# Three output tiles instead of two at the entry of a squared-ReLU MLP, with the third one in the small PSUM banks

### Which function is being tuned?

```python
hp = rmsnorm(xp, norm_mlp_w[i]) * (1.0 + cf_p) + sf_p      # cf, sf, gf: ada_modulation
xp = xp + gf_p * sq_relu_mlp(hp, mlp_w1[i], mlp_w2[i])

def rmsnorm(x, w):
    xf = x.astype(jnp.float32)
    xf = xf * lax.rsqrt(jnp.mean(xf * xf, axis=-1, keepdims=True) + EPS)
    return xf.astype(x.dtype) * w

def sq_relu_mlp(h, w1, w2):                    # w1: 1024 x 4096, w2: 4096 x 1024
    return jnp.square(jax.nn.relu(h @ w1)) @ w2
```

### What does the change do?

Tiles 0, 1 and 2 are multiplied piece by piece. Tile 2 uses PM[0] for the first part of the tokens, PM[1] for the second and PM[0] again for the third, after ScalarE has emptied it. ScalarE evicts the third tile to `acc32`: its first part behind the norm's sixteenth piece, the others after the evictions of tiles 0 and 1. Tile 3 is then multiplied whole into PA[1], and the first two modulation steps follow it. The weights are fetched in the new order. The diff, cut to its core:

```diff
+        third = (PM[0], PM[1], PM[0])
...
                 for pc in range(16):
                     fetch(w1[i, pc])
-                    if i < 3:
+                    if i < 3 and pc == 1:
+                        ada(i + 1, 0)
+                    if i < 3 and pc:
                         ada(i + 1, pc)
...
+            def first_three(i, wv, wv1):
+
+                q = nmlp(i)
+                if i % 2 == 0:
+                    pe.wait_ge(S["gcp"], at("gcp", i // 2, 2))
+                for r in range(3):
+                    cols, _, width = part_of(r)
+                    outs = (PA[0][:, cols], PA[1][:, cols], third[r][:, 0:width])
+                    for turn in ((0, 1, 2),) if r < 2 else ((0,), (1,), (2,)):
+                        for k in range(8):
+                            if 0 in turn:
+                                pe.wait_ge(S["hT"], at("hT", q, 8 * r + k))
+                            for o in turn:
+                                if (o, r, k) == (2, 2, 0):
+                                    pe.wait_ge(S["rt3"], at("rt3", i, 0))
+                                w = wv[:, k, o * 128:(o + 1) * 128] if o < 2 else wv1[:, k, 0:128]
+                                ins = mm(outs[o], w, hT[:, k, cols], k == 0, k == 7)
+                        if turn[-1] == 2:
+                            ins.then_inc(S["m1"], tick("m1", i, "third", r))
+                        else:
+                            ins.then_inc(S["m1"], tick("m1", i, turn[0]))
+                    if r == 0:
+                        norm_stats(q, 2)
+
             def mlp(i):
                 q = nmlp(i)
...
+                n0, wv0 = weights(8, 256)
+                n1, wv1 = weights(8, 256)
+                first_three(i, wv0, wv1)
+                release(n0, "m1", i, 1)
+                pe.wait_ge(S["rt"], at("rt", i, 1))
+                linear(1, wv1, 128, 8, 0, hT, True, True).then_inc(S["m1"], tick("m1", i, 3))
+                release(n1, "m1", i, 3)
+                if i < 3:
+                    pe.wait_ge(S["mods"], at("mods", i, 1))
+                    pe.wait_ge(S["rt3"], at("rt3", i, 2))
+                    ada(i + 1, 0)
+                    ada(i + 1, 1)
+                for pc in range(2, 16):
                     n, wv = weights(8, 256)
-                    if pc == 0:
-                        first_two(q, wv, opened)
-                    for oo in range(2) if pc else ():
+                    for oo in range(2):
                         ft = pc * 2 + oo
-                        pe.wait_ge(S["rt"], at("rt", i, ft - 2))
+                        pe.wait_ge(S["rt"], at("rt", i, ft - 2 if ft > 4 else 0))
                         linear(ft % 2, wv, oo * 128, 8, 0, hT, True, True).then_inc(S["m1"], tick("m1", i, ft))
...
+                def third_tile(r):
+                    cols, _, width = part_of(r)
+                    act.wait_ge(S["m1"], at("m1", i, "third", r))
+                    act.activation(out=acc32[:, cols], in_=third[r][:, 0:width], func=AF.Relu).then_inc(
+                        S["rt3"], tick("rt3", i, r))
+
+                normed(q, mb, 24, *(((0, 2), (4, 8)) if i % 2 == 0 else ((0, 0), (3, 8))),
+                       lambda p: third_tile(0) if p == 15 else None)
                 for ft in range(32):
-                    act.wait_ge(S["m1"], at("m1", i, ft))
-                    if ft >= 2:
+                    if ft > 2:
                         act.wait_ge(S["h1T"], at("h1T", i, ft - 2))
                     else:
                         act.wait_ge(S["hT"], at("hT", q, 23))
+                    if ft == 2:
+                        third_tile(1)
+                        third_tile(2)
+                        continue
+                    act.wait_ge(S["m1"], at("m1", i, ft))
                     act.activation(out=rt[ft % 2], in_=PA[ft % 2][:, 0:T], func=AF.Relu).then_inc(S["rt"], tick("rt", i, ft))
...
                 for ft in range(32):
-                    dve.wait_ge(S["rt"], at("rt", i, ft))
-                    tt(h1T[:, ft, :], rt[ft % 2], rt[ft % 2], ALU.mult).then_inc(S["h1T"], tick("h1T", i, ft))
+                    if ft == 2:
+                        dve.wait_ge(S["rt3"], at("rt3", i, 2))
+                    else:
+                        dve.wait_ge(S["rt"], at("rt", i, ft))
+                    root = acc32 if ft == 2 else rt[ft % 2]
+                    tt(h1T[:, ft, :], root, root, ALU.mult).then_inc(S["h1T"], tick("h1T", i, ft))
```

More of the change, by code:

```diff
@@ L41 @@
     "scond", "ada_mm", "mods", "sq", "acc", "sq_mm", "sd", "rstd", "tf", "hT",
-    "m1", "rt", "h1T", "m2h", "m2", "x",
+    "m1", "rt", "rt3", "h1T", "m2h", "m2", "x",
     "cdft", "Ya", "Yv", "mid", "mida", "midz", "cosft", "cosa", "ldft", "fTa", "fTv", "fo", "fta",
@@ L567, in mlp @@
                     if i < 3:
-                        if pc == 0:
-                            pe.wait_ge(S["mods"], at("mods", i, 1))
                         ada(i + 1, pc)
@@ L998, in inverse, with normed @@
                     S["rstd"], tick("rstd", q, r))
-            def normed(q, mb, b_off, squares, inverses, ahead_of_last=None):
+            def normed(q, mb, b_off, squares, inverses, behind=None):
                 if q:
@@ L1005, in normed @@
                 for p in range(24):
-                    if p == 16 and ahead_of_last is not None:
-                        ahead_of_last()
                     for r in range(1, 3):
@@ L1016, in normed @@
                                    bias=mb[:, b_off + k, u:u + 1]).then_inc(S["hT"], tick("hT", q, p))
+                    if behind is not None:
+                        behind(p)
             def mlp(i):
@@ L1020, in mlp @@
                 q = nmlp(i)
-                normed(q, mb, 24, *(((0, 2), (4, 8)) if i % 2 == 0 else ((0, 0), (3, 8))))
+                def third_tile(r):
[5 more added lines that the diff above has]
+                       lambda p: third_tile(0) if p == 15 else None)
                 for ft in range(32):
-                    act.wait_ge(S["m1"], at("m1", i, ft))
-                    if ft >= 2:
+                    if ft > 2:
                         act.wait_ge(S["h1T"], at("h1T", i, ft - 2))
@@ L1041, in keep @@
                             S["Ya"], tick("Ya", i, t))
-                normed(q, mods[i % 2], 0, (5, 10), (7, 13), lambda: keep(0, 4))
+                normed(q, mods[i % 2], 0, (5, 10), (7, 13), lambda p: keep(0, 4) if p == 15 else None)
                 keep(4, 10)
```

### Where does the old version spend its time?

How to read it: one execution, slowest core, us unless ns; L and a number is a source line. 1 busy time by engine, 2 the same in 40 slices (tenths; PEclk the granted TensorE clock), 3 DMA queues, 4 the chain that set the end, 5 groups by cost and what they waited for, 6 DMA issues and landing times.

```text
span 2519.3 us, 44759 instructions; the slowest of 8 cores (2509.3 to 2519.3 us)
## 1 busy us (share of the span) xinstructions
PE 2339.4 (93%) x16862; PEld 1296.1 (51%) x16862; DVE 1153.7 (46%) x1549; ACT 1029.2 (41%) x1417; POOL 381.8 (15%) x470
## 2 busy tenths in 40 slices
PE   2999899998999979999999989999999998989998
PEld 1555455544555544555555545555455554545554
DVE  0766388755331145431148726875533114453213
ACT  2766477624220045321046746774232104452101
POOL 1010455200111000111000025540011100000000
PEclk9999999999999989999999998999999998999999
DMA  9383322123666422567642313221356654123333
GB/s 200 71 144 64 80 81 77 60 59 67 117 116 116 80 84 34 101 118 128 134 84 51 58 43 93 86 81 47 59 103 122 116 95 109 18 46 64 59 60 100
DMA packets 71087, 215.87 MB, mean 86 GB/s; under 512 B 7776, under 2 KB 10208, under 8 KB 70880
## 3 DMA queue, kind: packets, MB, share of 16 engines
q0 software_dynamic: 42912, 151.28, 34.6%
q1 hardware_dynamic: 27968, 61.74, 7.1%
HBM read 332.78 MB, written 31.46 MB: 145 GB/s over the span
## 4 chain that ended last, share of the span: by engine, by line
PE 82%; ACT 5%; DVE 5%; issue 4%; DMA 3%; ACTq 0%; DVEq 0%; SPq 0%; POOL 0%; POOLq 0%
PE pa L476 78%; PE pm L476 5%; DMA arena<-xT 2%; DVE arena L1307 2%; DVE arena L1310 2%; ACT arena L1015 1%; ACT arena L1258 1%; DMA arena<-ssd_w_zx 1%; ACT arena L975 1%; ACT arena L1243 0%; ACT arena L994 0%; DVE pm L1310 0%; ACT arena L1161 0%; DVE arena L1438 0%; ACT arena L989 0%
## 5 line engine op out<-in xcount | busy, mean ns | idle before, releaser
L476 PE MATMUL pa<-arena 128*128 128x512 bf16 (+5 forms) x14550 | 2238.5, 314 | 97.5 <-ACT arena L1102 26.3
L476 PEld LDWEIGHTS pa<-arena 128*128 128x128 bf16 (+2 forms) x14550 | 1187.4, 100 | 1065.0 <-issue 252.0
L1310 DVE TENSOR_TENSOR arena<-arena 128x1024 bf16<-128x1024 bf16 (+5 forms) x448 | 401.2, 908 | 440.8 <-ACT arena L1029 369.3
L1307 DVE SCALAR_TENSOR_TENSOR arena<-pa,arena 128x1279 f32<-128x1279 f32 (+3 forms) x164 | 203.5, 1255 | 466.2 <-PE pa L476 435.4
L1029 ACT ACTIVATE arena<-pa 128x1280 f32<-128x1280 f32 x128 | 158.0, 1237 | 392.8 <-PE pa L476 392.8
L982 ACT ACTIVATE arena<-arena 128x1280 bf16<-128x1280 f32 x56 | 71.0, 1268 | 564.2 <-DVE arena L1307 474.5
L476 PE MATMUL pm<-arena 128*128 128x2 bf16 (+4 forms) x2312 | 205.4, 210 | 73.2 <-ACT arena L975 22.3
L403 POOL TENSOR_TENSOR arena<-arena 128x512 bf16<-128x512 bf16 x160 | 208.8, 1308 | 307.6 <-PE pm L476 284.9
L1243 ACT ACTIVATE arena<-pa 128x512 bf16<-128x512 f32 x320 | 189.6, 599 | 123.5 <-PE pa L476 118.8
L1310 DVE TENSOR_TENSOR arena<-pa,arena 128x512 bf16<-128x512 f32 (+4 forms) x308 | 185.6, 614 | 107.2 <-PE pa L476 76.7
L1307 DVE SCALAR_TENSOR_TENSOR arena<-arena 128x512 f32<-128x512 f32 (+4 forms) x294 | 185.9, 689 | 76.4 <-ACT arena L1071 29.6
(11 more groups left out here) (44 smaller groups left out, 319.7 us busy)
## 6 DMA issues: line engine op xcount, KB each, us to landing
arena<-mlp_w POOLq DMA_DIRECT2D x128, 512.0 KB, 6.9
arena<-ada_w POOLq DMA_DIRECT2D x96, 512.0 KB, 5.1
st_out<-arena SPq DMA_DIRECT2D x80, 256.0 KB, 2.1
arena<-ssd_w_zx POOLq DMA_DIRECT2D x32, 512.0 KB, 6.0
arena<-xT SPq DMA_DIRECT2D x16, 640.0 KB, 12.4
arena<-ssd_w_out POOLq DMA_DIRECT2D x16, 512.0 KB, 9.4
arena<-dftA SPq DMA_DIRECT2D x16, 512.0 KB, 7.7
x_spill<-arena SPq DMA_DIRECT2D x8, 640.0 KB, 8.0
```

The source lines that it names most:

```text
L476: return pe.matmul(out, lhsT, rhs, start=start, stop=stop, skip_group_check=True)
L1307: return dve.scalar_tensor_tensor(out=out, in0=in0, scalar=scalar, in1=in1, op0=op0, op1=op1)
L1310: return dve.tensor_tensor(out=out, in0=in0, in1=in1, op=op)
```

### What were the times without the change?

| | |
|---|---|
| timed, median of 3 | 2519.75 us (2519.44 to 2520.02) |
| profiled execution, span of its slowest core (core 7) | 2519.3 us |
| spans of the 8 cores | 2509.3 to 2519.3 us |
| TensorE (PE) busy | 2339.4 us, 93% |
| VectorE (DVE) busy | 1153.7 us, 46% |
| ScalarE (ACT) busy | 1029.2 us, 41% |
| granted TensorE clock, die 0 and die 1 | 0.981 and 0.980 |
| the chain that ended last, by engine | PE 82%, ACT 5%, DVE 5%, issue 4%, DMA 3% |

### What happened to the run time?

New time over old: 0.9974, so close to no change.

The changed kernel takes 2514.48 us, the median of ten runs, against 2520.96 us for ten runs of the kernel before: a ratio of 0.9974, with a 95% interval of 0.9964 to 0.9983, or 6.5 us less. In one experiment, the one with the third multiply unread, most timed executions had two cores at a granted clock of about 0.97, so its argument goes by the stages of the profiled execution and not by the kernel's time.

The account below looks back on a forecast made before the run. Bound by the norm at the four MLP entries, closely followed by TensorE; 4.4 us moved less four costs kept 1.8, 1.3, 1.8 and 1.8 us in layers 0 to 3, 6.7 us in all: 2513.0 us, between 2509.5 and 2517.5 us.

Parts of the forecast that it names:

- The move: At each MLP entry, one of two tiles after the norm, 4.4 us, moves into TensorE's waits for pieces.
- all four costs: At the MLP entries: later statistics 0.3 us, eviction 0.6 us, wait for second eviction 1.2 us, open modulation step 0.5 us.
- the last part's statistics come about 0.3 us later: At the norm's last part, three multiplies per piece delay ScalarE about 0.3 us; 0.8 us in layers 1 and 3.
- the eviction of the third tile's first part costs ScalarE 0.6 us: In ScalarE's gapless stretch of 16 norm pieces, the added eviction costs 0.6 us.
- tile 3 waits for the second eviction: After the norm, the next whole tile waits for the second eviction, not the first: half of 2.37 us, 1.2 us.
- a modulation step comes into the open: The first modulation step, 0.54 us, formerly under the first eviction, stands open in three layers, some 0.5 us.
- behind the entries TensorE runs without gaps, so it reaches the end: After the four MLP entries, TensorE has no gaps, so the entries' 6.7 us gain reaches the kernel's end.
- The strongest way to the other side: Half clock through the first part of all four entries: each loses some 3.4 us, time 2533 us; slower 0.06.

Follow-up runs that it names:

- the one with the third multiply unread: Kernel before with the new weight and modulation order, plus a third multiply per norm piece into the small banks, never evicted or used; ratio 1.0101 (1.0084 to 1.0118).

### Why was the prediction right, and where it was off?

The main cause of the measured outcome is that one of the two output tiles which TensorE multiplied after the norm is now multiplied while it waits for the norm's pieces. That takes one tile, 4.33 us, off the end of each of the four MLP entries; 2.1 to 2.4 us per entry are kept by the medians of the eight cores, 8.9 us in all, and the kernel takes 6.5 us less (ratio 0.9974, 0.9964 to 0.9983). With the new order of weights and modulation alone, and tile 2 multiplied whole after the norm, the kernel took 2519.73 us against 2518.47 us: no gain. With a third multiply added to every piece whose product was dropped, the entries became 0.4 to 0.7 us longer than that, not shorter. So neither the order nor a busier TensorE is the cause.

The forecast was 2513.0 us, 6.7 us less than before, from four entries that keep 1.8, 1.3, 1.8 and 1.8 us. The move gained as forecast, and all four costs showed up. That the measured 2514.48 us lies so close is partly luck, as two steps were off in opposite directions.

The first is the size of the gain at the entries, 8.9 us and not 6.7 us: 2.1, 2.2, 2.1 and 2.4 us. All costs were there, and most were put somewhat too high:

- Forecast: the last part's statistics come about 0.3 us later in layers 0 and 2, 0.8 us in layers 1 and 3. In layers 0 and 2 it was 0.32 us. In layers 1 and 3 it was 0.4 and 0.64 us, the most oversized term. The first pieces did run at half the clock there in the changed kernel too, but then came back to 0.215 us per multiply.
- Forecast: the eviction of the third tile's first part costs ScalarE 0.6 us. The stretch grew by 0.48 us, from 8.19 to 8.67 us: the eviction is 0.57 us long, and the next piece starts 0.48 us after it. With the eviction moved to VectorE the stretch was 8.18 us and the entries were 0.3 to 0.5 us shorter by the medians.
- Forecast: tile 3 waits for the second eviction, 1.2 us. Tile 3 started 1.13 us later behind the first eviction than tile 2 had. When tile 3 was made to wait for the first eviction alone, the entries were 0.9 to 1.0 us shorter, on half of the cores in layer 3, whose other half was held up by a lower clock; the kernel took 2508.13 us.
- Forecast: a modulation step comes into the open, 0.5 us. It was 0.40 us.

These costs against 4.33 us leave 8.0 us in the four entries. Some 0.5 us more are shorter waits of ScalarE for the last multiply of a tile, and the other 0.4 us lie in layers 1 and 3, where some cores of the kernel before had longer entries than others.

The Trainium skill's page "VectorE: DVE Perf Modes", in its section on the TRN2 errata, gives ScalarE's PSUM to SBUF operations 172 cycles plus one per element at 1.2 GHz. For 512 elements that is an estimate of 570 ns, and the 0.57 us of the third tile's eviction in the trace agrees.

The second is the step "behind the entries TensorE runs without gaps, so it reaches the end". About 1.7 of the 8.9 us did not, by the medians: between the entries of layers 2 and 3 the changed kernel took 365.3 us, the kernel before 364.0 us, and between layers 0 and 1 it took 364.5 and 363.8 us. The rest of the way to 6.5 us wasn't traced, as the timed medians are of other executions and of their slowest cores. In layer 3's Fourier mixer 26 multiplies took 7.45 us at a granted clock of 0.78, before 5.76 us at 1.00. In the stage just before them, in which TensorE waits for other engines between short groups of multiplies, the clock was 0.80 after and 0.67 before, and that stage took 25.3 and 25.7 us. So before the change more of the lower clock fell into that stage, where 2.3 us more of TensorE's work cost 0.4 us, and after it into the burst, where it is paid in full. The prediction left out that these stretches come in several lengths. The length isn't tied to the entry's work alone: with the third tile's first eviction on VectorE three cores showed 5.76 us and five 7.45 us in one execution, and with the tensors of tiles 0 and 1 exchanged all eight showed 5.76 us. Yet in both profiled executions of the changed kernel all eight cores showed the longer one. Whether the change makes it likelier, and what decides where the lower clock falls, stays open.

The strongest way to the other side, the clock at half through the whole first part of every entry, did not happen. In layer 1 the first two pieces and a part of the third ran at half the clock (timeline of the changed kernel's layer 1 entry, weight loads among the multiplies):

```profile
1001.13 1.01 PE L479 MATMUL pa<-arena 128*128 128x512 bf16 x2 [0.77 <-ACT arena L1043]
...
1001.95 0.15 PEld L479 LDWEIGHTS pa<-arena 128*128 128x128 bf16 x1 [0.28 <-issue]
...
1002.37 0.15 PEld L479 LDWEIGHTS pa<-arena 128*128 128x128 bf16 x1 [0.28 <-issue]
...
1002.80 0.15 PEld L479 LDWEIGHTS pm<-arena 128*128 128x128 bf16 x1 [0.28 <-issue]
...
1008.25 0.39 ACT L1024 ACTIVATE arena<-pa 128x256 f32<-128x256 f32 x1 [1.67 <-PE pa L479]
```

The loads follow each other every 0.43 us there, as each multiply takes that long, and ScalarE then waits 1.67 us for the statistics. In layer 0 three multiplies took 0.645 us from the first piece on. The Trainium skill's page "TensorE: Matmul & The Clock Gate", in the section on the back-to-back issue gap, puts the gap of isolated matmuls at the columns over 1.2 GHz, or over 2.4 GHz plus 2.5 ns. For 512 columns that is an estimate of 427 or 216 ns, and the trace's 0.43 and 0.215 us agree, here with a weight load to every multiply. A smaller form of that rival was seen: with the tensors of tiles 0 and 1 exchanged, four of the eight cores ran the first four pieces of layer 3's entry at half the clock, and their entry took 33.25 us, not 31.99 us.

### What carries over to other kernels?

Where TensorE follows another engine's pieces, a further independent output tile fits into its waits and comes off the end behind them; what is kept is the tile less what the move opens, here 4.33 us less about 2.2 us. Look at which eviction the next whole tile then waits for: exchanging two buffers, so that it waits for the one that comes free first, was worth another 1.0 us at an entry where the clock was the same. An eviction that is put into the gapless stretch of the engine that sets the pace is paid nearly in full, 0.48 of 0.57 us.

### What did the runs show of the hardware that was not expected?

The stretches between the entries, whose instructions are the same in the kernel before, the changed one and the ones with a moved eviction or an exchanged tensor, differ by more than the disputed terms of a change this small: medians of 363.4 to 365.4 us from layer 2's entry to layer 3's, and 778.8 to 784.6 us from layer 1's to layer 2's. Much of it is the granted clock of a few bursts. For the shorter stretch it is the burst of 26 multiplies told above. In the longer one, 24 multiplies of layer 2's mixer took 6.17 us (granted clock 0.72 on core 1) on every core of the changed kernel, and 4.49 us (1.00 on core 0) on every core with the tensors exchanged: 1.7 of the 2.0 us between 780.8 and 778.8 us. With the eviction on VectorE, another stage of 74 multiplies there took 15.3 us at 0.78, not 13.2 us at 1.00: 2.1 of the 3.8 us between 784.6 and 780.8 us. What the rest is was not settled. The eight cores of one execution agree within 0.1 us at the entries of layers 0 and 2 of the changed kernel, so a change to an entry is read far better from the entry itself than from the kernel's time. In layers 1 and 3 single cores can differ by more than 1 us, and there cores with the same clock have to be compared.
